# Attention scores: one full-height matmul for two heads, on tokens left in sequence order

### Which function is being tuned?

```python
ATT_GROUPS = ((128, 1), (512, 4), (2048, 16))
def dilated_window_attention(q, k, v, slopes, dilation, radius):
    """Query t attends to t + dilation*j, |j| <= radius. ..."""
    ...
    qs = jnp.pad(to_sub(q), ...).reshape(b, dilation, h, nb, blk, dh)
    ...
    kw, vw = windows(k), windows(v)
    ...
    scores = jnp.einsum('bdhnqe,bdhnke->bdhnqk', qs, kw) * (dh ** -0.5)
    scores = scores - slopes[:, None, None, None] * (rel * dilation).astype(jnp.float32)
    scores = jnp.where(valid, scores, NEG_INF)
    m = jnp.max(scores, axis=-1, keepdims=True)
    lse = m + jnp.log(jnp.sum(jnp.exp(scores - m), axis=-1, keepdims=True))
    o = jnp.einsum('bdhnqk,bdhnke->bdhnqe', jnp.exp(scores - lse), vw)
    ...
```

### What does the change do?

The keys are kept twice as wide: for each head a full-height tile in which the other head's 64 partitions are zero (KZA). One matmul with all 128 partitions of the queries then streams both heads' keys one after the other and writes both heads' scores side by side in one PSUM bank; two banks alternate between tiles. The copy and the scaling of the keys are each done in two instructions of 64 partitions, and the zeros are set once by four memsets of VectorE. ScalarE no longer sorts the tokens: q, k, v and the squares of q are copied in sequence order, and TensorE reads queries, keys, values and squares through strided views (every 4th token in group 1, every 8th in group 2).

```diff
--- before.py
+++ after.py
@@ -453,7 +453,7 @@
 
 
         OG = [at(f"OG{g}", 64 + 16 * g, [P, NPAIR, T]) for g in range(NG)]
-        KA = [at(f"KA{v}", 112 + 8 * v, [P, T]) for v in range(2)]
+        KZA = [at(f"KZA{v}", 112 + 8 * v, [P, 2, T]) for v in range(2)]
         QA = [at(f"QA{v}", S0 + 4 * v, [P, T]) for v in range(2)]
         VR, ASQ = at("VR", S0 + 8, [P, T]), at("ASQ", S0 + 12, [P, T])
         VZ = at("VZ", S0 + 16, [P, 10, 2, P])
@@ -482,32 +482,14 @@
         def att_block(i, pos):
             return Block("attn", i // 6, 3 * (i % 6) + pos)
 
-        def score_half(t, h):
-
-            return SPS[h][:, 256 * (t % 2):256 * (t % 2) + 256]
-
-        def tile(a, t):
-
-            return a[:, P * t:P * t + P]
-
-        def sub_order(g, a):
-
-            r = (1, 4, 8)[g]
-            return a.rearrange("p (s d) -> p d s", d=r) if g else a
-
-        def in_order(g, a):
-
-            r = (1, 4, 8)[g]
-            return a.rearrange("p (d s) -> p d s", d=r) if g else a
-
         def key_view(g, t, kz):
 
             if g == 0:
                 a, b = max(P * t - 64, 0), min(P * t + 192, T)
-                return kz[:, a:b], b - a, 64 if t == 0 else 0
+                return kz[:, :, a:b], b - a, 64 if t == 0 else 0
             if g == 1:
-                return kz[:, 256 * (t // 2):256 * (t // 2) + 256], 256, 0 if t % 2 else 128
-            return kz[:, P * t:P * t + P], P, 0
+                return kz[:, :, :].rearrange("p h (s d) -> p d h s", d=4)[:, t // 2], 256, 0 if t % 2 else 128
+            return kz[:, :, :].rearrange("p h (s d) -> p d h s", d=8)[:, t], P, 0
 
         def key_width(g, t):
             return (192 if t in (0, 7) else 256, 256, P)[g]
@@ -519,6 +501,14 @@
             if g == 1:
                 return [(t // 2 * 2, 0), (t // 2 * 2 + 1, P)]
             return [(t, 0)]
+
+        def value_view(g, j):
+
+            if g == 0:
+                return VR[:, P * j:P * j + P]
+            if g == 1:
+                return VR[:, :].rearrange("p (s d) -> p d s", d=4)[:, j // 2, P * (j % 2):P * (j % 2) + P]
+            return VR[:, :].rearrange("p (s d) -> p d s", d=8)[:, j, :]
 
         def gate_block(m):
             return Block("gateb", m // 2, m % 2)
@@ -549,11 +539,9 @@
                 if t == 0:
                     pe.wait_ge(kz_done, i + 1)
                     pe.wait_ge(qa_ready, i + 1)
-                keys, w, _ = key_view(g, t, KA[i % 2])
-                for h in range(2):
-                    r = slice(64 * h, 64 * h + 64)
-                    mm = pe.matmul(score_half(t, h)[:, 0:w], tile(QA[i % 2], t)[r, :], keys[r, :], start=True, stop=True)
-                mm.then_inc(s_ready, 1)
+                keys, w, _ = key_view(g, t, KZA[i % 2])
+                pe.matmul(SPS[t % 2][:, 0:2 * w].rearrange("p (h k) -> p h k", h=2), att_tokens(g, t)(QA[i % 2][:, :]),
+                          keys, start=True, stop=True).then_inc(s_ready, 1)
 
             def turn(i, t):
 
@@ -590,7 +578,7 @@
 
                 pe.wait_ge(vr_ready, i + 1)
                 for j in range(NT):
-                    tr = pe.transpose(DP[att_block(i, 2).slot][:, P * j:P * j + P], tile(VR, j), IDENT)
+                    tr = pe.transpose(DP[att_block(i, 2).slot][:, P * j:P * j + P], value_view(i % NG, j), IDENT)
                 tr.then_inc(vt_ready, 1)
 
             def square_sums(i, pos):
@@ -601,7 +589,8 @@
                     pe.wait_ge(art_ready, i)
                 for t in range(NT):
                     o = 16 * pos + 2 * t
-                    mm = pe.matmul(SUMS[:, o:o + 2], tile(ASQ, t), BLK[:, 0:P:64], start=True, stop=True)
+                    sq = ASQ[:, P * t:P * t + P] if pos else att_tokens(i % NG, t)(ASQ[:, :])
+                    mm = pe.matmul(SUMS[:, o:o + 2], sq, BLK[:, 0:P:64], start=True, stop=True)
                 mm.then_inc(sums_done, 1)
 
             def spread_k(i):
@@ -713,11 +702,9 @@
             def take_v(i):
                 b = att_block(i, 2)
                 act.wait_ge(mm_done, b.n + 1)
-                g = i % NG
-                moves = [(0, 0, T)] if g else [(0, 64, 896), (896, 0, 64), (960, 960, 64)]
+                moves = [(0, 0, T)] if i % NG else [(0, 64, 896), (896, 0, 64), (960, 960, 64)]
                 for to, at_, n in moves:
-                    cp = act.activation(in_order(g, VR[:, to:to + n]), sub_order(g, DP[b.slot][:, at_:at_ + n]),
-                                        ACT.Copy)
+                    cp = act.activation(VR[:, to:to + n], DP[b.slot][:, at_:at_ + n], ACT.Copy)
                 cp.then_inc(vr_ready, 1)
 
             def spread_v(i):
@@ -741,10 +728,8 @@
                 act.wait_ge(mm_done, b.n + 1)
                 if i:
                     act.wait_ge(spread_ready, i)
-                g = i % NG
-                act.activation(in_order(g, ASQ[:, :]), sub_order(g, DP[b.slot][:, :]), ACT.Square).then_inc(asq_ready, 1)
-                act.activation(in_order(g, QA[i % 2][:, :]), sub_order(g, DP[b.slot][:, :]), ACT.Copy,
-                               scale=col("qn")).then_inc(qa_ready, 1)
+                act.activation(ASQ[:, :], DP[b.slot][:, :], ACT.Square).then_inc(asq_ready, 1)
+                act.activation(QA[i % 2][:, :], DP[b.slot][:, :], ACT.Copy, scale=col("qn")).then_inc(qa_ready, 1)
                 act.wait_ge(qa_ready, i + 1)
                 act.sem_inc(psum_free[b.slot], 1)
 
@@ -752,10 +737,12 @@
                 b = att_block(i, 1)
                 act.wait_ge(mm_done, b.n + 1)
                 act.wait_ge(sums_done, 2 * i + 1)
-                g = i % NG
-                act.activation(in_order(g, ASQ[:, :]), sub_order(g, DP[b.slot][:, :]), ACT.Square).then_inc(asq_ready, 1)
-                act.activation(in_order(g, KA[i % 2][:, :]), sub_order(g, DP[b.slot][:, :]), ACT.Copy,
-                               scale=col("kn")).then_inc(kraw_ready, 1)
+                act.activation(ASQ[:, :], DP[b.slot][:, :], ACT.Square).then_inc(asq_ready, 1)
+                for h in range(2):
+                    r = slice(64 * h, 64 * h + 64)
+                    cp = act.activation(KZA[i % 2][r, h, :], DP[b.slot][r, :], ACT.Copy,
+                                        scale=COL[r, COLS["kn"]:COLS["kn"] + 1])
+                cp.then_inc(kraw_ready, 1)
 
             def roots(i):
                 act.wait_ge(sums_done, 2 * i + 2)
@@ -833,6 +820,9 @@
         def attn_dve(dve):
             dve.wait_ge(pr_out, 48)
             dve.wait_ge(nt_used, KD)
+            for v in range(2):
+                for h in range(2):
+                    dve.memset(KZA[v][64 - 64 * h:128 - 64 * h, h, :], 0.0)
             dve.memset(VZ[:, :, :, :], 0.0)
 
             def maximum(i, t):
@@ -843,9 +833,9 @@
                     dve.wait_ge(sb_ready, i + 1)
                 if u >= 2:
                     dve.wait_ge(p_ready, u - 1)
-                _, w, off = key_view(g, t, KA[i % 2])
+                _, w, off = key_view(g, t, KZA[i % 2])
                 for h in range(2):
-                    x = dve.scalar_tensor_tensor(out=SS[t % 2][:, h, 0:w], in0=score_half(t, h)[:, 0:w],
+                    x = dve.scalar_tensor_tensor(out=SS[t % 2][:, h, 0:w], in0=SPS[t % 2][:, w * h:w * h + w],
                                                  scalar=RQ[i % 2][:, t, h:h + 1], in1=SBI[g][:, h, off:off + w],
                                                  op0=ALU.mult, op1=ALU.add)
                 x.then_inc(s_read, 1)
@@ -870,8 +860,11 @@
             def scale_k(i):
                 b = att_block(i, 1)
                 dve.wait_ge(spread_ready, i + 1)
-                k = KA[i % 2][:, :]
-                dve.tensor_tensor(k, k, DP[b.slot][:, :], ALU.mult).then_inc(kz_done, 1)
+                for h in range(2):
+                    r = slice(64 * h, 64 * h + 64)
+                    k = KZA[i % 2][r, h, :]
+                    x = dve.tensor_tensor(k, k, DP[b.slot][r, :], ALU.mult)
+                x.then_inc(kz_done, 1)
                 dve.wait_ge(kz_done, i + 1)
                 dve.sem_inc(psum_free[b.slot], 1)
```

### What does the profiler show before the change?

One profiled execution on the slowest core, in us unless ns is written; L12 is line 12 of the kernel. 1 busy time (PEld: TensorE's weight loads), 2 busy tenths in 40 slices (PEclk: granted clock), 3 DMA queues, 4 the chain that ended last, 5 costly groups with the idle time before them and its releaser, 6 DMA issues. The chain is left out here.

```text
span 3614.2 us, 45557 instructions
## 1 busy us (share of the span) xinstructions
PE 3432.4 (95%) x17928; PEld 2826.6 (78%) x17928; DVE 1471.5 (41%) x2236; ACT 1018.5 (28%) x1737; POOL 1347.0 (37%) x1164
## 2 busy tenths in 40 slices
PE   6999999999999999989999999999899999999998
PEld 5777777767788888878777887888678877777877
DVE  4333333343444444436743333333453134444433
ACT  3334333421334333330131111111212134342221
POOL 4222222224333333333543333443442455554543
PEclk9999999979999999999999999999999999999999
DMA  2010000002111111121311111111231111111122
GB/s 103 30 30 30 30 30 30 30 18 86 49 33 32 38 27 38 27 88 64 129 66 47 46 46 46 46 46 48 81 107 47 53 50 40 49 44 47 58 87 76
DMA packets 104033, 187.72 MB, mean 52 GB/s; under 512 B 32312, under 2 KB 64696, under 8 KB 101184
## 3 DMA queue, kind: packets, MB, share of 16 engines
q1 hardware_dynamic: 103872, 185.48, 16.2%
HBM read 158.33 MB, written 27.12 MB: 51 GB/s over the span
## 5 line engine op out<-in xcount | busy, mean ns | idle before, releaser
L303 PE MATMUL DP<-XH,WH 128*128 128x512 f32 x2608 | 850.1, 407 | 23.3 <-POOL WL L251 23.3
L249 POOL CAST WH<-WRAW 128x1024 fp32r<-128x1024 f32 (+2 forms) x257 | 263.8, 1026 | 1580.3 <-issue 959.8
L303 PE MATMUL DP<-XL,WH 128*128 128x512 f32 x2608 | 811.9, 393 | 0.0
L303 PE MATMUL DP<-XH,WL 128*128 128x512 f32 x2608 | 810.4, 392 | 0.0
L251 POOL TENSOR_TENSOR WL<-WRAW,WH 128x1024 fp32r<-128x1024 f32 (+2 forms) x257 | 588.3, 2289 | 20.7
L303 PEld LDWEIGHTS DP<-XH,WL 128*128 128x128 f32 x2608 | 492.8, 189 | 107.2
L303 PEld LDWEIGHTS DP<-XL,WH 128*128 128x128 f32 x2608 | 493.0, 189 | 106.9
L303 PEld LDWEIGHTS DP<-XH,WH 128*128 128x128 f32 x2608 | 463.2, 190 | 142.2 <-issue 48.1
L848 DVE SCALAR_TENSOR_TENSOR SS<-B,RQ,SBI 128x256 f32<-128x256 f32 (+2 forms) x192 | 74.5, 430 | 312.1 <-PE B L555 312.1
L699 ACT ACTIVATE PP<-SS,NM 128x256 f32<-128x256 f32 (+2 forms) x192 | 88.4, 461 | 257.4 <-DVE NM L855 257.4
L367 DVE TENSOR_TENSOR XR<-XR,B 128x1024 f32<-128x1024 f32 x88 | 106.5, 1219 | 101.6 <-PE B L347 101.6
(11 more groups left out here) (468 smaller groups left out, 5217.8 us busy)
## 6 DMA issues: line engine op xcount, KB each, us to landing
WRAW<-in_w_up SPq DMA_DIRECT2D x44, 512.0 KB, 3.6
WRAW<-in_w_attn SPq DMA_DIRECT2D x36, 512.0 KB, 3.6
WRAW<-in_w_down SPq DMA_DIRECT2D x22, 512.0 KB, 3.6
XR<-in_x SPq DMA_DIRECT2D x8, 1024.0 KB, 8.8
WRAW<-in_w_dn SPq DMA_DIRECT2D x16, 512.0 KB, 3.4
aa_dram<-AA SPq DMA_DIRECT2D x12, 512.0 KB
YY<-yy_dram SPq DMA_DIRECT2D x12, 512.0 KB, 4.1
WRAW<-in_w_lrux SPq DMA_DIRECT2D x10, 512.0 KB, 3.5
```

The source lines that it names most:

```text
L249: pool.tensor_copy(WH[b.slot][:, 0:b.kt, :], WRAW[b.slot][:, 0:b.kt, :]).then_inc(w_hi, 1)
L303: mm = pe.matmul(DP[b.slot][:, half * H:half * H + H], w[b.slot][:, k, :], x[:, k, half * H:half * H + H], start=one, stop=end)
```

### What were the times without the change?

| what | value |
|---|---|
| time, median of 3 (lowest to highest) | 3616.41 us (3604.11 to 3625.84) |
| profiled execution, its own time / span | 3616.41 us / 3614.2 us |
| TensorE matmuls busy | 3432.4 us, 95% of the span |
| VectorE / ScalarE / GpSimd busy | 1471.5 / 1018.5 / 1347.0 us |
| mean granted TensorE clock | 0.977 |
| 70 to 730 us (attention): matmuls busy, granted clock | 653.26 of 660 us, 1.00 |
| the same stretch: VectorE, ScalarE busy | 228.89, 258.95 us |
| waits of TensorE from 70 to 790 us for the exponentials, ahead of the transposes | 6.7 us, 12 times |
| key copy (ScalarE, 128x1024), 12 times | mean 1101 ns |
| key scaling (VectorE, 128x1024), 12 times | mean 1221 ns |

### What happened to the run time?

The edit cost 1.8% of the run time.

The kernel takes 3678.98 us (median of 4, 3667.72 to 3682.15) against 3610.35 us of the kernel before measured beside it (median of 4): a ratio of 1.018, 95% interval 1.0162 to 1.0199. It is slower by some 65 us (0.018 x 3610).

A forecast was written before the change was run, and what follows sets the result against it. TensorE was taken to bound the attention stretch, so its added time lengthens the kernel: +12 us for full-height scores and +2 us for waits of the first transposes gave 3631 us, range 3618 to 3668.

The forecast's parts named there:

- a halved rate on strided keys: Scores in the attention stretch: if stride halved TensorE's rate on keys, 39 us more, 3670 us; chance one in six.
- full height and the waits it was to bring: Attention stretch: full-height scores add 12 us, later first scores of 12 rounds delay the first transposes by 2 us.
- the price of full height: Attention scores: 0.93 us against 0.73, so +0.2 us on 56 tiles, +0.1 on 8, about 0 on 32: +12 us.
- The pair's 0.73 us: Attention stretch before: a 256-wide half-height score pair pushes the next projection matmul by 0.73 us.
- the entry: Each full-height score: about 0.12 us estimated on top of 0.81 us for streaming its 512 columns.
- the first transposes: Each of 12 rounds: the first score feeds the first transpose; a later score adds 0.2 us each, +2 us.
- what bounds the stretch: Attention stretch, 70 to 730 us: TensorE, busy 653 of 660 us, sets the pace; its added microseconds lengthen the kernel.
- what is hidden: Second halves of key copy and scaling (1.1 and 1.22 us) should fit before the scores; dropped reordering gives nothing.

### Why was the prediction wrong in size, though right in direction?

**The main cause.** The changed kernel is 1.8% slower because TensorE reads its operands of groups 1 and 2 with a step of 4 or 8 float32 elements (16 or 32 bytes). With the full-height score kept and only the token order put back, so that every read is contiguous, the kernel took 3623.6 us, a ratio of 1.000 to the kernel before (0.9976 to 1.0025). With the half-height pairs of before and only the strides, it took 3677.9 us, 1.0158 (1.0121 to 1.0195). In the attention stretch, from the first square sums of TensorE to its first transpose of the softmax statistics, the changed kernel took 66.6 us longer than before, and the strides alone 53.8.

**The step that failed: the weight given to strided reads.** The prediction named this outcome, a halved rate on strided keys with 39 us more, 3670 us, but gave it one chance in six and left it out of the forecast of 3631 us; its range ended at 3668, below the measured 3679. That 3670 comes near 3679 is luck: it holds 14 us for full height and the waits it was to bring, which cost nothing that can be measured, and lacks the 28 us of square sums and clock told below. No row of the trace of before has TensorE streaming a strided tile, so that nothing there spoke for full speed either. What was measured, from the start of the projection matmul ahead of a score to the start of the second one behind it (0.91 us with nothing between them):

| score | before | changed, strided | full height, contiguous | half-height pair, strided |
|---|---|---|---|---|
| group 1, 256 keys a head, step 16 bytes | 1.76 us | 2.74 us | 1.77 us | 2.34 us |
| group 2, 128 keys a head, step 32 bytes | 1.56 us | 1.86 us | 1.36 us | 1.90 us |

That makes 32 x 0.98 + 32 x 0.30 = 41 us for the scores over before. The same strides cost the half-height pairs 32 x 0.58 + 32 x 0.34 = 29 us, so 12 of the 41 come only with the full-height score; between the whole times of the two kernels (1.018 and 1.0158) this is lost in the noise. When the keys alone were sorted, a score of group 1 took 1.79 us although its queries were still strided weights, so the cost is on the moving side. The Trainium skill, "Advanced Engine Details and Errata", section "SBUF Cachelines", says that an access which goes to a different 16-byte line each time pays a penalty. The runs agree at both steps (2.74 against 1.77 us, 1.86 against 1.36 us), in which each element lies in a line of its own; a step that keeps two in one line was not tried, so they do not tell this rule from one by which any step costs.

**Not in the prediction at all: strided weights with almost nothing behind them.** The square sums stream two columns through each weight tile, so loading is nearly their whole time: in one round, of eight tiles, the weight loads were busy for 3.81 us strided and 1.86 contiguous. The eight sums of a round took 3.65 us strided and 1.70 contiguous; eight of the twelve rounds are strided: 8 x 1.95 = 15.6 us, and the busy time of these matmuls grew by 15.8 (44.3 to 60.1). Behind six of the eight the clock fell to 0.50 (1.2 GHz), for 34 us in all. With these squares alone sorted the kernel took 3665.0 us, ratio 1.0117, and the clock stayed at 1.00 from 80 to 730 us. So of the 66.6 us that the attention stretch grew, scores are 41, square sums 16 and the strided transposes of the values 0.4, while TensorE waited 2.8 us less for the exponentials. The remaining 12 fit the clock: 34 us at half speed cost up to 17 us, an estimate, and with the squares sorted the stretch was 23.1 us shorter, 8.8 more than their own busy time explains. What the clock alone costs was not measured.

**Wrong: the price of full height.** The prediction charged 0.93 us for a contiguous score of 512 columns against 0.73 for the pair, +12 us over the kernel. Measured, it is 0.01 us dearer with 512 columns and 0.20 us cheaper with 256. Both terms were mis-sized. The pair's 0.73 us was read up to the start of the first projection matmul behind it; up to the second one the pair costs 1.76 - 0.91 = 0.85 us. The full-height score costs 1.77 - 0.91 = 0.86: widths of 256, 384 and 512 columns take 1.36, 1.57 and 1.77 us, 0.2 us for each 128 columns, as charged, so that the entry is 0.05 us and not 0.12. The half-height pair went by 1.36 + 0.2 us for each 128 keys of a head (1.56, 1.76): its fixed 0.45 us is what the second half of the columns replaces, evenly at 256 keys and with 0.2 us to spare at 128. Alone, full height moved the time by nothing that can be measured; the 32 x 0.2 = 6 us spared at 128 keys do not show in its attention stretch either (665.1 us, 6.7 of them at the low clock, against 663.3 before), and where they went stays open.

**Wrong, small: the first transposes.** They were to wait 2 us more. With full height and contiguous reads they waited 7.5 us against 6.7; in the changed kernel 3.9, as the slower TensorE gives the exponentials time: with the keys alone sorted it was 7.3 again.

**Right: what bounds the stretch, and what is hidden.** TensorE set the time: the 66.6 us that it lost in the attention stretch came out at the end, some 65 us. The second halves of the key copy and key scaling did fit, since the kernel that keeps them with contiguous reads is at 1.000. Dropping the reordering gave nothing: ScalarE's copy of the queries takes 1108 ns in either order.

### What carries over to other kernels?

A reordering that rides on a copy which is needed anyway can be free, as it was here; the same reordering as a strided view of TensorE's operand is paid at each read, on the engine that bounds the kernel. If the traces show no strided operand on an engine, there is no price for one: do not put it at full speed, and price the loads of short matmuls apart from the moving side. And price a matmul by how far it pushes the second matmul behind it, less the time of the same matmuls with nothing between: read up to the first one, the old pair seemed 0.12 us cheaper than it was.

### What did the runs show of the hardware?

- A float32 moving operand with a step of 16 bytes: 512 columns pushed the next work 0.97 us further than contiguous ones (2.74 against 1.77 us); with a step of 32 bytes, 256 columns 0.50 us further (1.86 against 1.36 us). That is 0.24 and 0.25 us for each 128 columns at both steps, on top of 0.2 us contiguous: more than twice the time, and no dearer at the longer step.
- Half-height pairs lost less by the same steps: 0.58 us for 256 keys a head (2.34 against 1.76 us) and 0.34 us for 128 (1.90 against 1.56 us).
- A strided weight load cost 0.02 us where 512 columns were streamed through it (1.79 against 1.77 us), and was laid bare where it was two columns (3.65 against 1.70 us for eight tiles). Transposes of strided tiles lost little: 12.8 against 12.4 us of busy time in all.
- Two half-height float32 matmuls of 256 columns and one full-height matmul of 512 columns took the same time when contiguous, 1.76 and 1.77 us.
- ScalarE read PSUM with a step of 4 or 8 elements, to sort the tokens, at the speed of the plain order: 1108 ns for 128x1024 either way.
- The granted clock fell behind the strided square sums: from 1.00 to 0.50 from 107.5 to 114.3 us, after sums that began at 105.07 us; not once from 80 to 730 us where these were contiguous (though it did there from 64.1 to 70.9 us).
